# Attention of two block kinds, taken two heads at a time

**Trace summary.** One profiled execution on the slowest core, in us unless ns is written; L12 is line 12 of the kernel. 1 busy time (PEld: TensorE's weight loads), 2 busy tenths in 40 slices (PEclk: granted clock), 3 DMA queues, 4 the chain that ended last, 5 costly groups with the idle time before them and its releaser, 6 DMA issues.

```text
span 3274.0 us, 43266 instructions
## 1 busy us (share of the span) xinstructions
PE 3201.9 (98%) x15851; PEld 2681.5 (82%) x15851; DVE 1960.2 (60%) x2740; ACT 1256.6 (38%) x1940; POOL 169.6 (5%) x167
## 2 busy tenths in 40 slices
PE   8999999999999999999999999989999999989999
PEld 6888877888888888887788888989888887978887
DVE  6765556546764667447565544898555464565543
ACT  3222323543222422226552233656334344443332
POOL 1000011000000000000030000332000001000000
PEclk9999998899999999999999999999999999999999
DMA  6543341004543355323035533555333320023332
GB/s 181 171 141 97 101 123 55 1 27 135 169 133 103 109 160 167 103 85 94 14 97 169 171 97 97 154 156 154 102 90 103 96 84 25 21 76 98 96 103 71
DMA packets 388392, 346.13 MB, mean 106 GB/s; under 512 B 12304, under 2 KB 340429, under 8 KB 388269
## 3 DMA queue, kind: packets, MB, share of 16 engines
q1 hardware_dynamic: 388269, 344.49, 35.0%
HBM read 338.22 MB, written 2.10 MB: 104 GB/s over the span
## 4 chain that ended last, share of the span: by engine, by line
PE 89%; DVE 7%; ACT 1%; SPq 1%; issue 1%; DMA 1%; POOL 0%; DVEq 0%; ACTq 0%; POOLq 0%
PE ps L977 26%; PE ps L979 26%; PE ps L978 26%; PE ps L1067 4%; PE ps L1056 2%; DVE w_lo L1745 2%; PE ps L1044 1%; SPq L876 1%; PE ps L1609 0%; PE ps L1610 0%; PE ps L1608 0%; DVE t L2987 0%; DVE F L2601 0%; DMA t<-F 0%; DVE t L2596 0%
## 5 line engine op out<-in xcount | busy, mean ns | idle before, releaser
L977 PE MATMUL ps<-a_hi,w_hi 128*128 128x512 f32 (+1 forms) x2984 | 1130.1, 379 | 30.9 <-DVE t L2990 10.9
L978 PE MATMUL ps<-a_lo,w_hi 128*128 128x512 f32 (+1 forms) x2984 | 1123.6, 377 | 0.0
L979 PE MATMUL ps<-a_hi,w_lo 128*128 128x512 f32 (+1 forms) x2984 | 1123.3, 376 | 0.0
L1745 DVE TENSOR_TENSOR w_lo<-w_raw,w_hi 128x1024 fp32r<-128x1024 f32 (+1 forms) x526 | 641.1, 1243 | 172.0 <-ACT w_hi L1725 169.2
L1725 ACT ACTIVATE w_hi<-w_raw 128x1024 fp32r<-128x1024 f32 (+1 forms) x526 | 543.5, 1046 | 353.0 <-PE ps L979 299.5
L977 PEld LDWEIGHTS ps<-a_hi,w_hi 128*128 128x128 f32 x2984 | 563.3, 189 | 140.9 <-issue 28.5
L978 PEld LDWEIGHTS ps<-a_lo,w_hi 128*128 128x128 f32 x2984 | 563.6, 189 | 103.2 <-issue 1.7
L979 PEld LDWEIGHTS ps<-a_hi,w_lo 128*128 128x128 f32 x2984 | 563.4, 189 | 103.2
L977 PE MATMUL ps<-hs_hi,w_hi 128*128 128x512 f32 x1008 | 392.7, 390 | 1.0 <-DVE hs_lo L2957 1.0
L978 PE MATMUL ps<-hs_lo,w_hi 128*128 128x512 f32 x1008 | 392.2, 389 | 0.0
L979 PE MATMUL ps<-hs_hi,w_lo 128*128 128x512 f32 x1008 | 392.1, 389 | 0.0
(11 more groups left out here) (372 smaller groups left out, 3211.5 us busy)
## 6 DMA issues: line engine op xcount, KB each, us to landing
w_raw<-in_ffn_w_up SPq DMA_DIRECT2D x220, 512.0 KB, 4.7
w_raw<-in_ffn_w_down SPq DMA_DIRECT2D x154, 512.0 KB, 3.5
ada_raw<-in_ada_w SPq DMA_DIRECT2D x96, 512.0 KB, 3.9
w_raw<-in_ffn_w_gate SPq DMA_DIRECT2D x88, 512.0 KB, 5.0
w_raw<-in_ev_w_in SPq DMA_DIRECT2D x20, 512.0 KB, 4.3
w_raw<-in_attn_w_qkv SPq DMA_DIRECT2D x12, 512.0 KB, 3.7
w_raw<-in_ev_w_out SPq DMA_DIRECT2D x8, 512.0 KB, 4.5
w_raw<-in_mla_w_out SPq DMA_DIRECT2D x8, 512.0 KB, 3.5
```

The costliest lines, as they stand in the source:

```text
L977: mm(dst, hi, rhi, start=start, stop=False)
L978: mm(dst, hi, rlo, start=False, stop=False)
L979: return mm(dst, lo, rhi, start=False, stop=stop)
L1745: nc.vector.tensor_tensor(w_lo[:, s, 0:width], w_raw[:, s, 0:width], w_hi[:, s, 0:width].bitcast(F32), ALU.subtract).then_inc(lo_made.sem, 1)
```

**Old kernel.**

| what | value |
|---|---|
| median of 3 runs | 3282.55 us (3279.22 to 3284.23) |
| span of the profiled execution | 3274.0 us |
| TensorE matmul busy | 3201.9 us (98%) |
| TensorE weight loads busy (they overlap matmuls) | 2681.5 us (82%) |
| VectorE busy | 1960.2 us (60%) |
| ScalarE busy | 1256.6 us (38%) |
| GpSimd busy | 169.6 us (5%) |

**Task.**

```python
def _probs(scores, mask):
    s = jnp.where(mask, scores.astype(jnp.float32), -MASK_BIG)
    m = jnp.max(s, axis=-1, keepdims=True)
    p = jnp.where(mask, jnp.exp(s - m), 0.0)
    l = jnp.sum(p, axis=-1, keepdims=True)
    l_safe = jnp.where(l > 0, l, 1.0)
    return p / l_safe, (m + jnp.log(l_safe))[..., 0]
...
        p_c, _ = _probs(s_c, cmp_end[None, :] <= t[:, None])
        o_c = jnp.einsum('bghqn,bngd->bqghd', p_c.astype(qc.dtype), vc)
...
        return gc[..., 0:1] * o_c + gc[..., 1:2] * o_s + gc[..., 2:3] * o_w
...
    return jnp.concatenate([o_a, o_b], axis=-1) @ w_out
...
        sc = (jnp.einsum('bqhd,bkhd->bhqk', qn, k_nope) + jnp.einsum('bqhr,bkr->bhqk', qr, k_rope)) * scale
        p, _ = _probs(sc, k_pos[None, :] <= t[:, None])
        return jnp.einsum('bhqk,bkhd->bqhd', p.astype(v.dtype), v)
```

**Patch.** Heads come as pairs, and a step is one query block of both heads. VectorE multiplies the exponentials by the inverse row sum (and the gate) before they are turned, at each step. The values product has its operands exchanged: the values are stationary, the turned shares move, and the result stands as features x tokens, one head in partitions 0 to 63 and the other in 64 to 127, both branches of a pair of gated heads being added in PSUM. So the 32 transposes at the end and the tile of all heads are gone, and each finished pair is split into hi and lo straight from PSUM. ScalarE copies the turned blocks of the first head of a pair, VectorE those of the second. Scores run three steps ahead of the turns. Of the compressed branch, the maxima stay ahead of the loop; the rest is spread over the loop's steps: VectorE normalises, GpSimd spreads the turned shares of each head over four column groups with a mask, and TensorE adds a product into the pair's PSUM bank. The output weights of the first four tiles are loaded in two halves.

```diff
+            pairs = []
             for it in range(4):
...
+                    pairs.append(dict(q=sides(it) + [F_hi(it)[:, 0:P]], k=sides(6 + 2 * branch), mask=masks[:, 0, :], need=ph.qk0 + 6,
+                                      v=lambda kb, a, b=branch: v_tok[:, kb, b, HD * a:HD * a + HD],
+                                      gate=lambda c, a, at=it * 3 + 1 + branch: gates[:, c, at + 12 * a:at + 12 * a + 1],
+                                      out=it, first=branch == 0, last=branch == 1))
...
+                pairs.append(dict(q=sides(11 + i), k=sides(15 + i), mask=masks[:, 1, :], need=ph.qk0 + len(SPLIT),
+                                  v=lambda kb, a, i=i: v_tok[:, kb, 2 + i, HD * a:HD * a + HD],
+                                  out=4 + i, first=True, last=True))
+            ph.att = pair_plan(ph, pairs, work=work_even,
+                               later={5 + 3 * i: (F[:, f, :], F_hi(f), F_r[:, f, :]) for i, f in enumerate(SPLIT[6:])})
...
+
+            def o_tile(k):
+
+                return oT[:, 2 * k, :], oT[:, 2 * k + 1, :]
...
+            def pairs_attention(at, beside, added):
+
+                wk, n = at.work, at.steps
...
+                def scores(t):
+                    u, c = divmod(t, 4)
...
+                    if t >= 2:
+                        pe.wait_ge(sm_s.sem, at.sm0 + 2 * (t - 1))
+                    end = (c + 1) * P
+                    dst = [ps[:, at.bank(2 * (t % 2) + a), 0:end] for a in range(2)]
+                    q = [[x[:, c * P:end] for x in pair["q"][a]] for a in range(2)]
+                    k = [[x[:, 0:end] for x in pair["k"][a]] for a in range(2)]
+                    if len(q[0]) == 2:
+                        for a in range(2):
+                            mm(dst[a], q[a][0], k[a][0], start=True, stop=False)
+                        for a in range(2):
+                            mm(dst[a], q[a][0], k[a][1], start=False, stop=False)
+                        for a in range(2):
+                            mm(dst[a], q[a][1], k[a][0], start=False, stop=True).then_inc(s_s.sem, 1)
+                    else:
+                        for a in range(2):
+                            mm(dst[a], q[a][0], k[a][0], start=True, stop=True).then_inc(s_s.sem, 1)
+
+                def turn_(t):
+                    u, c = divmod(t, 4)
+                    col = (0, 128, 384, 768)[c]
+                    for a in range(2):
+                        pe.wait_ge(pn_s.sem, at.pn0 + 2 * t + a + 1)
+                        if t:
+                            pe.wait_ge(((pta_s, ptd_s)[a]).sem, (at.pta0, at.ptd0)[a] + t)
+                        for kb in range(c + 1):
+                            last = nc.tensor.transpose(ps[:, at.bank(4 + a), kb * P:(kb + 1) * P],
+                                                       wk.sm[u % 2][:, a, col + kb * P:col + (kb + 1) * P], ident[:, :])
+                        last.then_inc(t_s.sem, 1)
+
+                def values(t):
+                    u, c = divmod(t, 4)
+                    pair = at.heads[u]
+                    o = pair["out"]
+                    pe.wait_ge(pta_s.sem, at.pta0 + t + 1)
...
+                            mm(ps[:, at.bank(6 + o % 2), :], pair["q"][2], nought[:, :], start=True, stop=False)
+                    for kb in range(c + 1):
+                        for a in range(2):
+                            last = mm(ps[HD * a:HD * a + HD, at.bank(6 + o % 2), c * P:(c + 1) * P], pair["v"](kb, a),
+                                      wk.pT[t % 2][:, a, kb * P:(kb + 1) * P],
+                                      start=kb == 0 and "gate" not in pair, stop=kb == c and "gate" not in pair)
+                    last.then_inc(pv_s.sem, 1)
+
+                for t in range(3):
+                    scores(t)
+                for t in range(n + 1):
+                    if t < n:
+                        turn_(t)
+                    if t in beside:
+                        beside[t]()
+                    if t + 3 < n:
+                        scores(t + 3)
+                    if t:
+                        values(t - 1)
+                        if t - 1 in added:
...
+                    def compressed_turn(i):
+
+                        if i == 0:
+                            pe.wait_ge(vt_s.sem, ph.vt0 + 7)
+                        else:
+                            pe.wait_ge(cta_s.sem, cm.cta0 + 1)
+                        pe.wait_ge(cp_s.sem, cm.cp0 + i + 1)
                         for h in range(4):
-                            last = nc.tensor.transpose(ps[:, 2 + i, h * P:(h + 1) * P], cmp_p[:, i, h * P:(h + 1) * P], ident[:, :])
-                        last.then_inc(t_s.sem, 1)
-                    for i in range(2):
-                        pe.wait_ge(pta_s.sem, cm.pta0 + i + 1)
-                        for h in range(4):
-                            mm(ps[:, 4 + 2 * i + h // 2, 256 * (h % 2):256 * (h % 2) + 256], cmp_pT[:, 4 * i + h, :], vc[:, h % 2, :],
-                               start=True, stop=True).then_inc(pv_s.sem, 1)
-                    pe.wait_ge(o_s.sem, cm.o0 + 8)
-                    pe.wait_ge(vt_s.sem, ph.vt0 + 7)
-                    attention(ph.nsa)
-                    attention(ph.dil)
-                    pe.wait_ge(o_s.sem, ph.dil.o0 + 8)
-                    project_out(ph, o_tok, b + 24)
+                            last = nc.tensor.transpose(ps[:, 7, h * P:(h + 1) * P], cmp_p[:, i, h * P:(h + 1) * P], ident[:, :])
+                        last.then_inc(ct_s.sem, 1)
+
+                    def compressed_values(it):
+
+                        for a in range(2):
+                            pe.wait_ge(ce_s.sem, cm.ce0 + 2 * it + a + 1)
+                            last = mm(ps[HD * a:HD * a + HD, 6 + it % 2, :], vc[:, a, :], cmp_pd[:, a, :], start=False, stop=True)
+                        last.then_inc(cv_s.sem, 1)
+
+                    beside = {i - 3: lambda i=i: late_turn(i) for i in range(3, 7)}
+                    beside.update({4 + i: lambda i=i: compressed_turn(i) for i in range(2)})
+                    pe.wait_ge(vt_s.sem, ph.vt0 + 3)
+                    pairs_attention(ph.att, beside, {8 * it + 7: lambda it=it: compressed_values(it) for it in range(4)})
+                    project_out(ph, None, b + 24)
                 elif ph.kind == "mla":
                     half, n2 = ph.half, ph.n2
...
+            def pairs_attention(at, beside):
+
+                wk, n = at.work, at.steps
+                MX, L = pair_stats[:, 0, :, :, :], pair_stats[:, 1, :, :, :]
+
+                def exps(t):
+                    u, c = divmod(t, 4)
+                    col, width = (0, 128, 384, 768)[c], (c + 1) * P
+                    for a in range(2):
+                        act.wait_ge(sm_s.sem, at.sm0 + 2 * t + a + 1)
+                        part = wk.sm[u % 2][:, a, col:col + width]
+                        do(part, part, ACT.Exp, bias=MX[:, u % 2, a, c:c + 1], scale=-1.0,
+                           accum_out=L[:, u % 2, a, c:c + 1]).then_inc(p_s.sem, 1)
+
+                def take(t):
+                    width = (t % 4 + 1) * P
+                    act.wait_ge(t_s.sem, at.t0 + 2 * t + 1)
+                    if t >= 2:
+                        act.wait_ge(pv_s.sem, at.pv0 + t - 1)
+                    do(wk.pT[t % 2][:, 0, 0:width], ps[:, at.bank(4), 0:width], ACT.Copy).then_inc(pta_s.sem, 1)
+
+                def out_hi(t):
+
+                    pair = at.heads[t // 4]
+                    if t < 0 or t % 4 != 3 or not pair["last"]:
+                        return
+                    act.wait_ge(pv_s.sem, at.pv0 + t + 1)
+                    if "gate" in pair:
+                        act.wait_ge(cv_s.sem, at.ph.cmp.cv0 + pair["out"] + 1)
+                    do(at.ph.o_tile(pair["out"])[0], ps[:, at.bank(6 + pair["out"] % 2), :], ACT.Copy).then_inc(a_hi_s.sem, 1)
+
+                for t in range(3):
+                    exps(t)
+                for t in range(n):
+                    take(t)
+                    if t + 3 < n:
+                        exps(t + 3)
+                    out_hi(t - 2)
+                    if t in at.later:
+                        qk_hi(at.later[t])
+                    if t in beside:
+                        beside[t]()
+                out_hi(n - 1)
...
+            def pairs_attention(at, split0, beside):
+
+                wk, n = at.work, at.steps
+                MX, L, RL = (pair_stats[:, i, :, :, :] for i in range(3))
+                nsplit = [0]
+
+                def maxima(t):
+                    u, c = divmod(t, 4)
+                    pair = at.heads[u]
+                    col, width = (0, 128, 384, 768)[c], (c + 1) * P
+                    for a in range(2):
+                        dve.wait_ge(s_s.sem, at.s0 + 2 * t + a + 1)
+                        v.tensor_tensor_reduce(out=wk.sm[u % 2][:, a, col:col + width], in0=ps[:, at.bank(2 * (t % 2) + a), 0:width],
```

(115 more changed lines are left out.)

230 lines of the change are left out of this document (132 added, 98 removed).

**Forecast.** TensorE was taken to bound both changed attention stages, with VectorE the limit afterwards. Savings of 30, 12, 10 and 8 us sum to 60 us, less 13 us for TensorE holes and a lower clock: 3235 us, range 3210 to 3265.

**Outcome.** Faster: a run takes 1.6% less time than it did.

The kernel now takes 3225.24 us (median of four runs, 3220.66 to 3229.91) against 3280.89 us for the kernel before on the same chip (3274.66 to 3284.23). The ratio is 0.984, with a 95% interval of 0.982 to 0.986, so 55.6 us are saved; 3235 us had been forecast.

What follows compares the result with a forecast made beforehand.

Steps and rivals of the forecast that it cites:

- Two heads' products overlap: Both attention stages: two heads' products on different halves overlap on TensorE; values alone give back about 3 us a pair.
- VectorE becomes the limit: Attention loops: with added shares, copies and splits, VectorE limits at 10 us an even pair, 10.4 us a latent one.
- Twelve pairs take 12 x 10 + 3 us: Even attention loop: twelve head pairs at 10 us each plus 3 us to fill, saving 30 us.
- The compressed stretch moves into the loop: Even stage: the 24 us compressed stretch moves into the loop; 10 us counted saved, since its work comes back there.
- The latent loop saves 12 us: Latent attention: eight head pairs at 10.4 us each instead of 95 us in all, saving 12 us.
- The turnings save 8 us: End of both attention stages: the final turning of the output, 4.4 us, goes in both places, saving 8 us.
- 13 us are taken off for a lower clock: Whole sum: 13 us deducted because a VectorE-bound loop leaves TensorE holes, around which the granted clock had fallen to 0.79.
- The four terms: Savings of 30 us even loop, 12 us latent loop, 10 us compressed stretch and 8 us output turnings, 60 us together.
- The strongest other side: Both stages: no overlap, handshake holes keep clock low, 14 us a pair; 35 us lost, 18 saved; chance slower 0.08.

**Why the prediction was right.**

The kernel went from 3280.9 to 3225.2 us, 55.6 us less, inside the forecast range of 3210 to 3265 and 10 us below the forecast of 3235. The main cause is the new arrangement of the two attention stages: two heads taken together step by step, scores three steps ahead, every row normalised before its values product, and no turning of the output behind the stage. With only that arrangement new, the values products with their old operands and no two heads' products side by side, the kernel took 3240.2 us against 3277.8 us, 37.6 us less. The overlap of two heads' products on halves of TensorE is the rest: without it the kernel took 3241.0 us instead of 3225.2, so it is worth 15.8 us, or 18.1 us by the savings against before on each chip.

Of the 37.6 us only one part is read straight off the trace, the turning of the output, 4.20 + 4.37 us; it can go because the exchanged operands give results as features x tokens, and the run with the old operands simply leaves it out. The shorter front of the even stage (11.3 us), its loop (15.0 us) and the latent loop (4.8 us) are read from stretches of that run and no run isolates them. Of the loop's 15.0 us (131.11 to 116.15) an estimated 9 are the clock, which was 0.93 there before and 1.00 in that run: 0.93 of 131.11 are 122. Why it was lower before is open.

- **Two heads' products overlap.** Right. Sixteen values products took 1.09 us on two column halves against 2.05 us on the whole array, and six score products 0.96 us on two partition halves against 1.64 us. The size for the values was too large: predicted was half of 73.7 us, about 3 us of TensorE a pair. The 480 values products did fall to 38.9 us, 2.9 us a pair, but that agreement is luck: over the whole array in the new loop they took 61.5 us, so the overlap gave 22.6 us, 1.9 a pair. The other 12 us came with the new loop and its clock.

- **VectorE becomes the limit, at 10 us a pair in the even stage and 10.4 in the latent one.** The rates were nearly right, the reason half right. From the third on, the even pairs came every 10.3 us, the last, whose shares have no gate, every 8.6 to 9.0 us; eight latent pairs took 84.3 us, 10.5 each. The shares were undersized: an estimate of 2.3 us a pair from a 427 ns instruction with a constant operand, against 40.0 us measured over 12 pairs, 3.3 us. At the same 512 columns a share with one scalar for each row takes 485 ns and one with the gate as a second 544. The copies and the reciprocals, put at 1.9 and 0.7 us a pair though none of the rows named there shows them, came to 1.9 and 0.65. But VectorE wasn't the sole limit. With the shares cut to one column its busy time fell by 27 us in the stretches from the third pair on and in the latent loop, and the kernel by 7.4 us. In the even loop after, TensorE was busy 97.33 and VectorE 98.46 of 107.51 us, and the chain of waits runs through maxima (20.0%), exponentials on ScalarE (12.1%), copies (11.7%), turns (9.1%) and values (8.1%); in the latent loop TensorE was the fuller one, 81.93 against 76.56 of 84.33 us. As far as these shares tell, the pace is the hand-off between engines that are nearly equally loaded. That fits what the overlap passes on: in the stretch from the third pair on TensorE's busy time is 116.83 us without it and 97.33 us with it, 19.5 us less, and the stretch only 9.7 us shorter.

- **Twelve pairs take 12 x 10 + 3 us, saving 30.** From the loop's first score to the output projection they took 138.2 us (538.55 to 676.76) where 154.6 us had been, 16.4 us less. The step that failed is what the loop was said to hold: it was priced as pairs alone, and the turns and shares of the compressed branch, which run in it too, were charged to the next term. With them put ahead of the loop, it took 122.2 us, near the 123 of the sum, though it also had the better clock there, 0.96 against 0.89.

- **The compressed stretch moves into the loop and 10 us of it are saved.** The stretch ahead of the loop shrank by 17.6 us (23.17 to 5.53), more than forecast, but as bookkeeping: with the branch done ahead of the loop the kernel took 3223.8 us, 1.4 us less than with it inside. Hiding it gave nothing that shows. Both terms together were forecast at 40 us and came to 34.0 (17.6 + 16.4), so the two errors nearly cancelled. The front of the even stage, up to the third pair's first score, is shorter with the hiding and without it, 36.2 and 33.2 us against 46.6 before, so the hiding isn't the reason; which part of the new arrangement it is wasn't tried.

- **The latent loop saves 12 us.** It saved 9.8 (94.15 to 84.33). **The turnings save 8 us.** They saved 8.6.

- **13 us are taken off for a lower clock.** The four terms forecast at 60 us came to 52.4 us in the traces, so nearly 8 us were missing, but not for the reason given: the even loop fell 13.6 us short and the latent loop 2.2, the stretch ahead of the loop gave 7.6 us more. A low clock there was, but no lower than before where it counts: from the third even pair on the kernel before had 0.93 and the kernel after 0.97, and only up to the third pair, 36.23 us, did the kernel after have the lower one, 0.67 against 0.82. So a wrong allowance stood in for the terms that fell short, and part of the closeness to 3235 is luck.

  The link that the forecast drew, holes of TensorE and then a low clock, isn't borne out by two readings. The first is the loop after, where TensorE was idle for 5.3 of 40 us at the full clock:

```profile
600.00:620.00 20.00, 17.67 (x173) 12.21 (x173) 19.13 (x67) 13.27 (x42) 2.34 (x2) 1.00 0.00 1
620.00:640.00 20.00, 17.06 (x161) 11.38 (x159) 18.43 (x63) 13.04 (x43) 2.04 (x2) 1.00 0.01 2
```

  The second is the kernel before. Its stretch at 0.79 from 559 to 607 us had hardly a hole in it (46.73 of 48 us busy), and with the hole of 4.5 us ahead of it filled by products that nothing reads, it had the same 0.79. What lowers the clock there stays open.

- **The strongest other side: no overlap, 14 us a pair, about 3300 us.** By the forecast's own rates, 12.75 and 11.9 us a pair, the loss at 14 us comes to 32 us and not 35. Even with no overlap at all the even pairs came every 11.2 us, and the kernel took 3241.0 us, still 37.5 us less than before. The price of the handshakes was set too high: while TensorE has no spare time, as without the overlap (116.83 of 117.23 us busy), VectorE's added work is hidden behind it.

**What to carry to other kernels.**

Halving the time of one engine's instructions moves the end only as far as the next engine allows: here the products on halves ran nearly twice as fast, and half of what they freed on TensorE became time; VectorE then stood at 92% of the loop beside TensorE's 91%. So add up the other engines' work per step before counting such a gain, and price each added instruction by a row with its own operands, since a share with two scalars for each row took 544 ns where the row with a constant that it was estimated from took 427. When a change rearranges a stage, run the old instructions in the new arrangement too: it separates what the arrangement gives from what the faster instruction gives, and here the arrangement gave the larger part, 37.6 of 55.6 us. And look at the granted clock of a stretch before its time is put down to the work: here a part of the old loop's time was the clock's.

**What the runs showed of the hardware.**

Products on different halves of TensorE ran two at a time even where the program has all those of one half first: with the three score products of one head ahead of the other head's three, the trace shows them start in twos and six of 512 columns take 0.97 us (652.39 to 653.36). For the values the order counted: sixteen took 1.58 us one head after the other, 1.09 alternated, and 2.05 on the whole array.

An fp32 values product cost about the same with either operand moving: with the 64 value columns moving sixteen took 1.89 us, with 128 columns of shares moving and 128 value columns stationary 2.05. In both runs the next one started 0.11 us after the one ahead.

On VectorE each scalar that is read for each row, in place of a constant, added some 58 ns to a multiplication of 512 columns: 427 ns with a constant, 485 with the inverse row sum, 544 with the inverse row sum and the gate. The kernel after:

```profile
L2878 DVE TENSOR_SCALAR sq_sum<-rstd 128x512 f32<-128x512 f32 x1 | 0.4, 427 | 0.0
L2741 DVE TENSOR_SCALAR scores_even<-scores_even,pair_stats 128x512 f32<-128x512 f32 x8 | 3.5, 485 | 0.1
L2739 DVE TENSOR_SCALAR scores_even<-scores_even,pair_stats,gates 128x512 f32<-128x512 f32 x16 | 8.0, 544 | 0.3
```

VectorE's share of two blocks of 384 columns took 0.87 us alone and 1.63 us while GpSimd spread the compressed branch, in the timeline of the kernel after:

```profile
612.58 0.87 DVE L2739 TENSOR_SCALAR scores_even<-scores_even,pair_stats,gates 128x384 f32<-128x384 f32 x2
...
622.58 2.04 POOL L3524 TENSOR_TENSOR cmp_pd<-cmp_pT,cmp_own 128x512 f32<-128x512 f32 x2 [18.16 <-PE ps L1396]
623.59 1.63 DVE L2739 TENSOR_SCALAR scores_even<-scores_even,pair_stats,gates 128x384 f32<-128x384 f32 x2
```

The Trainium skill, page "SBUF — State Buffer", section Who interferes with whom, says that VectorE and GpSimd share a pair of ports that one of them locks for itself; this trace agrees, with 0.76 us lost here.

The granted clock was 0.50, 1.2 GHz, from 585 to 595 us of the kernel before, where TensorE was busy throughout. Ahead of that, from 571 to 581 us, TensorE had been busy for 9.26 of 10 us at 1.00, 2.4 GHz:

```profile
571.00:581.00 10.00, 9.26 (x71) 8.07 (x71) 7.01 (x27) 6.55 (x20) 0.00 (x0) 1.00 0.00 1
...
585.00:590.00 5.00, 5.00 (x26) 4.93 (x24) 2.02 (x6) 2.79 (x8) 0.00 (x0) 0.50 0.01 3
590.00:595.00 5.00, 5.00 (x19) 4.20 (x19) 2.16 (x10) 0.41 (x2) 0.00 (x0) 0.50 0.00 0
```
